# Sums of squares added on VectorE ahead of TensorE, and roots spread from a repeated column

### Which function is being tuned?

```python
def rms_norm(x, g, eps=NORM_EPS):
    xf = x.astype(jnp.float32)
    y = xf * lax.rsqrt(jnp.mean(xf * xf, axis=-1, keepdims=True) + eps)
    return (y * g.astype(jnp.float32)).astype(x.dtype)
...
h = h + memory_cross_attention(...)
h = h + swiglu_ffn(h, ffn_norm[i], ...)
...
h = _rmsnorm(x, norm2_g[l]) * (1.0 + sc2) + sh2
x = x + g2 * _conv_ffn(h, ...)
return _rmsnorm(x, final_g)
```

### Which lines change?

VectorE adds the squares of tiles 1 to 5 to those of tile 0, and TensorE sums that one tile at the end of the job, then tiles 6 and 7. The fillers there change from 6 and 7 to 2 and 6. In all norms the spread takes the column of roots, repeated, as its weights, and the identity as its moving operand; the diagonals are gone.

```diff
+    def square_at(self, t):
+        if not self.n_folded:
+            return self.sq[:, t % self.n_squares, :]
+        return self.sq[:, 1 + (t - 1) % (self.n_squares - 1) if t else 0, :]
+
     def square(self, act, t):
-        if t >= self.n_squares:
+        if self.n_folded:
+            if t >= self.n_squares:
+                act.wait_ge(self.folded, t - self.n_squares + 1)
+        elif t >= self.n_squares:
             act.wait_ge(self.summed, self.tiles(t - self.n_squares + 1))
-        act.activation(self.sq[:, t % self.n_squares, :], self.src(t), ACT.Square).then_inc(self.squared, 1)
+        act.activation(self.square_at(t), self.src(t), ACT.Square).then_inc(self.squared, 1)
+
+    def fold(self, dve, t):
+        dve.wait_ge(self.squared, t + 1)
+        if t >= 2:
+            dve.wait_ge(self.folded, t - 1)
+        total = self.square_at(0)
+        dve.tensor_tensor(total, total, self.square_at(t), ALU.add).then_inc(self.folded, 1)
...
+    def sum_folded(self, pe, bank):
+        pe.wait_ge(self.folded, self.n_folded - 1)
+        self.add_up(pe, 0, bank, True)
...
     def spread_roots(self, pe, bank):
         self.rows = bank
+        pe.wait_ge(self.inverted, self.turn + 1)
         for i in range(ST):
-            pe.wait_ge(self.laid, self.turn * ST + i + 1)
-            m = pe.matmul(bank[:, i * P:(i + 1) * P], self.k.ones, self.diagonal[:, i, :], start=True, stop=True)
+            m = pe.matmul(bank[:, i * P:(i + 1) * P], self.root[:, i:i + 1].to_broadcast([P, P]), self.k.ident, start=True,
+                          stop=True)
         m.then_inc(self.spread, 1)
...
-        inverse_root(dve, link, self.mean, self.root, self.t)
-        for i in range(ST):
-            dve.tensor_scalar(self.diagonal[:, i, :], self.k.ident, self.root[:, i:i + 1], None, ALU.mult).then_inc(self.laid, 1)
+        inverse_root(dve, link, self.mean, self.root, self.t, self.inverted)
...
-        if self.rms and c >= 1 and t == self.job.KT - 2:
-            self.sums(pe, c - 1)
 
     def tensor_end(self, pe):
         if self.rms:
...
-            self.k.keep_busy(pe, free, 6)
-            self.sums(pe, len(self.job.widths) - 1)
+            self.rms.sum_folded(pe, self.sums_bank())
+            self.k.keep_busy(pe, free, 2)
+            for t in range(self.FOLDED, self.rms.T):
+                self.rms.sum(pe, t, self.sums_bank())
             if not self.rms_later:
-                self.k.keep_busy(pe, free, 7)
+                self.k.keep_busy(pe, free, 6)
                 self.rms.spread_roots(pe, self.k.PS[:, q2 % 2 * 4 + 3, :])
                 self.k.keep_busy(pe, free, 8)
...
+        if self.rms:
+            for t in range(max(self.first(c), 1), min(self.first(c + 1), self.FOLDED)):
+                self.rms.fold(dve, t)
+                yield
```

More of the change, by code:

```diff
@@ L562, in __init__, with fold_first @@
         self.mean, self.root, self.t = small[:, 0, :], small[:, 1, :], small[:, 2, :]
-        self.diagonal = k.view(rows_at + S, ST, P)
+        self.n_folded, self.n_sums = 0, T
+    def fold_first(self, n):
+        self.n_folded, self.n_sums = n, self.T - n + 1
     def signals(self, st):
-        (self.squared, self.summed, self.averaged, self.rooted, self.laid, self.spread, self.scaled, self.rounded,
-         self.halved) = st.signals(9)
+        (self.squared, self.summed, self.averaged, self.rooted, self.inverted, self.spread, self.scaled, self.rounded,
+         self.halved, self.folded) = st.signals(10)
     def follow(self, norm, turn):
         self.turn = turn
-        (self.squared, self.summed, self.averaged, self.rooted, self.laid, self.spread, self.scaled, self.rounded,
-         self.halved) = (norm.squared, norm.summed, norm.averaged, norm.rooted, norm.laid, norm.spread, norm.scaled,
+        (self.squared, self.summed, self.averaged, self.rooted, self.inverted, self.spread, self.scaled, self.rounded,
+         self.halved) = (norm.squared, norm.summed, norm.averaged, norm.rooted, norm.inverted, norm.spread, norm.scaled,
                          norm.rounded, norm.halved)
@@ L577, in tiles, with add_up @@
         return self.turn * self.T + t
+    def square_at(self, t):
+        if not self.n_folded:
+            return self.sq[:, t % self.n_squares, :]
+        return self.sq[:, 1 + (t - 1) % (self.n_squares - 1) if t else 0, :]
     def square(self, act, t):
-        if t >= self.n_squares:
+        if self.n_folded:
+            if t >= self.n_squares:
+                act.wait_ge(self.folded, t - self.n_squares + 1)
+        elif t >= self.n_squares:
             act.wait_ge(self.summed, self.tiles(t - self.n_squares + 1))
-        act.activation(self.sq[:, t % self.n_squares, :], self.src(t), ACT.Square).then_inc(self.squared, 1)
-    def sum(self, pe, t, bank):
+        act.activation(self.square_at(t), self.src(t), ACT.Square).then_inc(self.squared, 1)
[5 more added lines that the diff above has]
+        dve.tensor_tensor(total, total, self.square_at(t), ALU.add).then_inc(self.folded, 1)
+    def sum(self, pe, t, bank):
+        pe.wait_ge(self.squared, self.tiles(t + 1))
+        self.add_up(pe, t, bank, t == 0)
+    def sum_folded(self, pe, bank):
+        pe.wait_ge(self.folded, self.n_folded - 1)
+        self.add_up(pe, 0, bank, True)
+    def add_up(self, pe, t, bank, first):
         self.bank = bank
-        pe.wait_ge(self.squared, self.tiles(t + 1))
+        squares = self.square_at(t)
         for i in range(ST):
-            m = pe.matmul(bank[:, i * P:(i + 1) * P], self.sq[:, t % self.n_squares, i * P:(i + 1) * P], self.k.ones,
-                          start=t == 0 and i == 0, stop=t == self.T - 1 and i == ST - 1)
+            m = pe.matmul(bank[:, i * P:(i + 1) * P], squares[:, i * P:(i + 1) * P], self.k.ones,
+                          start=first and i == 0, stop=t == self.T - 1 and i == ST - 1)
         m.then_inc(self.summed, 1)
@@ L630, in roots @@
     def roots(self, dve, link):
-        dve.wait_ge(self.summed, self.tiles(self.T))
+        dve.wait_ge(self.summed, self.turn * self.T + self.n_sums)
         sums = self.bank.rearrange("p (t n) -> p t n", n=P)[:, :, 0]
@@ L693 @@
     RIDES = 6
+    FOLDED = 6
     def __init__(self, k, rms=None, gate=None, after=None, flush=None, ahead=None, rider=None, rms_later=False):
+        if rms:
+            rms.fold_first(self.FOLDED)
         self.k, self.rms, self.gate, self.after, self.flush, self.rms_later = k, rms, gate, after, flush, rms_later
@@ L712, in await_free, with sums_bank @@
             self.rider.await_added(eng, self.RIDES)
-    def sums(self, pe, c):
-        q1 = self.stream.first_chunk(self.job) + 1
+    def sums_bank(self):
         assert self.job.tiles(1) < 4
-        for j in range(self.job.tiles(c)):
-            self.rms.sum(pe, self.first(c) + j, self.k.PS[:, q1 % 2 * 4 + 3, :])
+        return self.k.PS[:, (self.stream.first_chunk(self.job) + 1) % 2 * 4 + 3, :]
     def tensor(self, pe, c, t):
@@ L1713, in vector, with inverse_root, refine_root @@
                 yield
-def inverse_root(dve, link, v, r, t):
+def inverse_root(dve, link, v, r, t, done=None):
     link(dve.reciprocal(r, r))
-    refine_root(dve, link, v, r, t)
-def refine_root(dve, link, v, r, t):
+    refine_root(dve, link, v, r, t, done)
+def refine_root(dve, link, v, r, t, done=None):
     link(dve.scalar_tensor_tensor(out=t, in0=v, scalar=-0.5, in1=r, op0=ALU.mult, op1=ALU.mult))
     link(dve.tensor_tensor(t, t, r, ALU.mult))
-    link(dve.scalar_tensor_tensor(out=r, in0=t, scalar=1.5, in1=r, op0=ALU.add, op1=ALU.mult))
+    ins = dve.scalar_tensor_tensor(out=r, in0=t, scalar=1.5, in1=r, op0=ALU.add, op1=ALU.mult)
+    if done is None:
+        link(ins)
+    else:
+        ins.then_inc(done, 1)
 def norm(k, src, T, group, dst, sq, n_sq, ones, dim, eps=EPS, width=S, gain=None, shift=None, r=None, eps_op=ALU.add):
```

### What does the profiler show before the change?

The page is one execution under the profiler, slowest core; times in us unless marked ns, Lnnn a source line. Parts: engine busy times, 40 slices in busy tenths (PEclk is TensorE's granted clock), DMA queues, the critical chain, the costliest instruction groups (busy, mean ns, idle before and its releaser), DMA issues. The chain is left out here.

```text
span 3661.8 us, 48231 instructions
## 1 busy us (share of the span) xinstructions
PE 3558.5 (97%) x18635; PEld 2985.6 (82%) x18635; DVE 1793.9 (49%) x3390; ACT 1497.3 (41%) x3042; POOL 1440.6 (39%) x1307
## 2 busy tenths in 40 slices
PE   8999999999999999999999999999999999999999
PEld 7778977888878788788888878888888878888887
DVE  4657656453536754535443266444343266444343
ACT  4663234322344544353233245534343245534343
POOL 3221034445434344524544532245544532244543
PEclk9999999999999999999999999999999999999999
DMA  4110012454423022225543221023232221023231
GB/s 121 62 53 1 1 58 87 135 182 150 138 82 104 1 69 81 92 83 184 169 157 110 90 74 42 24 81 104 92 98 87 90 78 39 24 82 103 92 98 52
DMA packets 232830, 317.79 MB, mean 87 GB/s; under 512 B 9909, under 2 KB 149148, under 8 KB 232604
## 3 DMA queue, kind: packets, MB, share of 16 engines
q1 hardware_dynamic: 203206, 261.55, 22.2%
q10 hardware_dynamic: 29398, 53.17, 4.3%
HBM read 312.59 MB, written 2.10 MB: 86 GB/s over the span
## 5 line engine op out<-in xcount | busy, mean ns | idle before, releaser
L330 PE MATMUL banks<-split,split 128*128 128x512 f32 (+2 forms) x11760 | 2683.0, 389 | 19.1 <-ACT split L349 9.3
L330 PEld LDWEIGHTS banks<-split,split 128*128 128x128 f32 x11760 | 2181.2, 188 | 493.3 <-POOL split L353 16.9
L353 POOL TENSOR_TENSOR split<-kept,split 128x512 fp32r<-128x512 f32 (+2 forms) x1162 | 1351.5, 1167 | 1826.9 <-ACT split L349 1824.9
L349 ACT ACTIVATE split<-kept 128x512 fp32r<-128x512 f32 (+2 forms) x1162 | 648.3, 564 | 1543.9 <-PE banks L330 1502.7
L1474 DVE SCALAR_TENSOR_TENSOR work<-banks,kept,work 128x511 f32<-128x511 f32 (+1 forms) x176 | 120.5, 746 | 257.0 <-ACT work L1456 256.3
L810 DVE SCALAR_TENSOR_TENSOR work<-work,kept 128x512 f32<-128x512 f32 x168 | 195.5, 1164 | 6.0
L757 DVE TENSOR_TENSOR kept<-banks,kept 128x512 f32<-128x512 f32 x64 | 40.6, 685 | 264.0 <-PE banks L330 264.0
L759 DVE SCALAR_TENSOR_TENSOR kept<-banks,kept 128x512 f32<-128x512 f32 x48 | 33.3, 746 | 252.5 <-PE banks L330 252.5
L1059 PE MATMUL banks<-work 128*128 128x128 f32 x928 | 136.3, 276 | 0.3
L3154 PE MATMUL banks<-work 128*128 128x128 f32 x1088 | 127.7, 276 | 3.3 <-DVE work L3453 3.3
L506 DVE COPY work<-banks 128x512 f32<-128x512 f32 (+1 forms) x64 | 37.4, 644 | 188.0 <-PE banks L330 188.0
(11 more groups left out here) (406 smaller groups left out, 3187.1 us busy)
## 6 DMA issues: line engine op xcount, KB each, us to landing
work<-in_mod_w ACTq DMA_DIRECT2D x48, 1024.0 KB, 6.2
kept<-in_ffn_w SPq DMA_DIRECT2D x94, 512.0 KB, 4.7
kept<-in_w_up SPq DMA_DIRECT2D x88, 512.0 KB, 4.7
kept<-in_w_in SPq DMA_DIRECT2D x36, 1024.0 KB, 5.0
kept<-in_od_w_in SPq DMA_DIRECT2D x20, 1024.0 KB, 5.1
kept<-in_ffn_w SPq DMA_DIRECT2D x18, 1024.0 KB, 5.2
kept<-in_w_down SPq DMA_DIRECT2D x18, 1024.0 KB, 5.1
kept<-in_ev_w_in SPq DMA_DIRECT2D x8, 1024.0 KB, 5.2
```

The lines of the kernel that those rows point to most:

```text
L330: m = pe.matmul(self.bank(q, j), lhs, rhs, start=t == 0 and i == 0, stop=t == job.KT - 1 and i == 2)
L349: act.activation(self.weights(s, 0), self.source(s), ACT.Copy).then_inc(self.rounded, 1)
L353: pool.tensor_tensor(self.weights(s, 1), self.source(s), self.weights(s, 0), ALU.subtract).then_inc(self.k.slices_split, 1)
```

### What were the times without the change?

| | before |
|---|---|
| median of three runs | 3669.26 us (3664.25 to 3669.68) |
| span of the profiled execution | 3661.8 us |
| TensorE matmul busy | 3558.5 us, 97% |
| VectorE busy | 1793.9 us, 49% |
| ScalarE busy | 1497.3 us, 41% |
| GpSimd busy | 1440.6 us, 39% |
| L588, sums of squares, 872 matmul records | 104.4 us busy, 276 ns each |
| L596, spreading of roots, 136 matmul records | 270 to 377 ns each |

### What was predicted before the run?

The prediction took TensorE, busy for 97% of the span, to bound the kernel where the change acts. Its terms summed to 51.9 + 3.4 - 1 = 54 us off, so 3615 us, with a range of 3604 to 3634 us.

### Did it help?

The edit saved 1.5% of the run time.

The changed kernel takes 3612.16 us (median of four runs, 3609.54 to 3615.27) against 3668.11 us for the kernel before (four runs): a ratio of 0.9851, with a 95% interval of 0.9837 to 0.9865, that is 55.9 us less.

What follows compares the result with a forecast made beforehand.

Steps and rivals of the forecast that it cites:

- TensorE bounds the place, so its cuts come off in full: Weight-matmul stream in ten norms: 24 ones-matmuls go, 3.49 and 1.70 us a norm, 51.9 us for ten.
- The folded sum takes the place of fillers: End of the addition: one tile and two fillers stand for six fillers, 1.43 against 1.50 us, no difference.
- The spread starts 0.34 us earlier in ten norms: Behind the root: the spread can start as the first diagonal did, 0.34 us earlier, 3.4 us for ten norms.
- the seven other norms: Norms outside the ten: the spread mostly stands behind other work, so no gain was counted.
- Five additions of 1.19 us each on VectorE: VectorE: five 128x512 additions come, 5.95 us a norm, mostly hidden in waits of some 14 us between chunks.
- In the two additions of four slices a chunk the folds are tight, 1 us off: Two additions with only four slices a chunk: VectorE's added work is tight there, 1 us taken off in all.
- The way to a slower kernel: the folds hold up GpSimd's split of the weights: Fifty VectorE folds delay GpSimd's split; TensorE waits 50 x 1.31 = 65 us, ending at 3680 us; chance of slower 0.03.

### Why was the prediction right, and where its terms were off?

The main cause is TensorE's own time: in each of ten norms 24 small matmuls, the sums of squares of six tiles, stood between weight matmuls that follow one another without a gap, and they went. Shown: with the change kept and 24 filler matmuls of the same shape put back at those places the kernel took 3663.1 us, against 3612.2 us without them and 3667.2 us before the change. So 50.9 us hang on those matmuls alone. With only the old way of spreading put back it took 3617.7 us, and with the new spread as the only change 3663.6 us: of the 55.9 us the spread is worth 5.6 us by the first of these two times, 3.7 us by the second (whose interval reaches zero), and 3.2 us by the traces, in which the sums are worth 53.9 us.

The forecast of 54 us off was within 2 us of the 55.9 us measured, and a part of this nearness is luck: by the traces its terms were worth 57.1 us, some 3 us more than it added up, and a lower clock of TensorE, which it did not have, took some of that back.

- *TensorE bounds the place, so its cuts come off in full.* This was predicted at 51.9 us for ten norms, from the times between the start of a cut and the next weight matmul (3.49 and 1.70 us). The mechanism held. The size was a little low: chunk to chunk the three additions of the last job came 3.58 and 1.80 us closer together (17.64 to 14.06, 15.40 to 13.60), 5.38 us a norm. The start of a row is a poor mark, as a matmul begins in these rows before the one ahead of it has ended: the weight matmuls ahead of the second cut end at 3641.14, 0.16 us after the cut's row begins, and from there to the cut's own end at 3642.93 it is 1.79 us. The interval between two events behind the cut on another engine is the better measure.
- *The folded sum takes the place of fillers.* This was predicted as no difference (1.43 against 1.50 us). From the last additions to the row of the means it took 3.56 us before and 3.55 us after: right.
- *The spread starts 0.34 us earlier in ten norms.* It starts 0.33 us earlier, and the scaling too. No gain was counted in the seven other norms; that was right: the four behind the state space take 6.35 us from means to scaling in both traces, and the other three 3.08, 4.22 and 2.97 us before, 2.99, 4.23 and 2.98 us after.
- *Five additions of 1.19 us each on VectorE.* This was mis-sized: a fold took 680 to 1258 ns, 695 ns in the median and 889 ns in the mean. The price had been taken from additions of another stage; only 12 of the 50 folds cost so much, those that began 0.03 to 0.11 us behind a split of GpSimd. It did not matter, because nothing waited for the folds: with 4 of 512 columns added, the time was 3614.3 us.
- *In the two additions of four slices a chunk the folds are tight, 1 us off.* This step missed: nothing came off. There the second chunk's additions wait 0.53 us for TensorE and the third's 2.56 us, and the two jobs gave 5.72 and 5.71 us like the eight others:

```profile
632.81 2.48 DVE L783 TENSOR_TENSOR kept<-banks,kept 128x512 f32<-128x512 f32 x4 [12.99 <-PE banks L330]
635.21 2.97 DVE L601 TENSOR_TENSOR work<-work 128x512 f32<-128x512 f32 x3
638.70 1.29 DVE L783 TENSOR_TENSOR kept<-banks,kept 128x512 f32<-128x512 f32 x2 [0.53 <-PE banks L330]
640.09 1.49 DVE L601 TENSOR_TENSOR work<-work 128x512 f32<-128x512 f32 x2
644.14 1.29 DVE L783 TENSOR_TENSOR kept<-banks,kept 128x512 f32<-128x512 f32 x2 [2.56 <-PE banks L330]
```

  The brackets give VectorE's idle time before an instruction and what ended it: as long as VectorE's next addition still waits for TensorE, the folds ahead of it are free. At 1.19 us each the first three would have ended at about 638.8 (635.21 + 3.57), behind the 638.70 at which the tile was there; at 0.99 us (2.97 for three) they ended before it.
- *The way to a slower kernel: the folds hold up GpSimd's split of the weights.* It was there, and too small. Split rows of the same job in the changed kernel, GpSimd:

```profile
633.98 0.75 POOL L353 TENSOR_TENSOR split<-kept,split 128x256 fp32r<-128x256 f32 x1 [1.99 <-ACT split L349]
635.40 1.08 POOL L353 TENSOR_TENSOR split<-kept,split 128x256 fp32r<-128x256 f32 x1 [0.67 <-ACT split L349]
636.75 0.88 POOL L353 TENSOR_TENSOR split<-kept,split 128x256 fp32r<-128x256 f32 x1 [0.26 <-ACT split L349]
638.06 0.74 POOL L353 TENSOR_TENSOR split<-kept,split 128x256 fp32r<-128x256 f32 x1 [0.44 <-ACT split L349]
```

  A split of 0.74 us takes 1.08 and 0.88 us while the folds from 635.21 to 638.18 run, and GpSimd still waits for ScalarE before each of them, so TensorE sees nothing of it. Over the whole execution TensorE's weight matmuls waited 22.9 us for GpSimd's splits after the change and 23.8 us before. The Trainium skill, "GPSIMD Engine Reference", section 1 (Specifications), says that GpSimd's SBUF interfaces are shared with VectorE and are contended by VectorE instructions with two SBUF inputs; the trace agrees, with 0.34 and 0.14 us.

The ten norms give 57.1 us in the two traces, yet the profiled spans differ by 48.5 us. The profiled execution after was the slowest of its four, and the clock took part of the gain back in it. Two timeline rows of the same 42 weight matmuls, of before and then of after:

```profile
2220.05 9.84 PE L330 MATMUL banks<-split,split 128*128 128x512 f32 x42
```

```profile
2192.69 11.38 PE L330 MATMUL banks<-split,split 128*128 128x512 f32 x42
```

The view by stretches shows the granted clock there and at three more places after the change (columns: stretch, its length, busy us of TensorE, its weight loads, VectorE, ScalarE, GpSimd, then the clock, the DMA share, GB/s):

```profile
22.50:25.90 3.40, 3.40 (x20) 3.40 (x20) 0.36 (x3) 1.47 (x2) 0.00 (x0) 0.58 1.09 363
551.50:554.90 3.40, 3.40 (x10) 2.63 (x10) 3.40 (x4) 2.52 (x5) 2.59 (x3) 0.57 0.70 238
1500.40:1503.80 3.40, 3.40 (x10) 2.66 (x10) 3.40 (x3) 2.19 (x4) 2.96 (x3) 0.57 0.80 278
2193.30:2196.70 3.40, 3.40 (x11) 2.65 (x10) 2.47 (x10) 0.42 (x1) 0.67 (x1) 0.57 0.00 0
```

and the places in the kernel before that answer to them:

```profile
20.80:24.20 3.40, 2.79 (x23) 2.67 (x24) 1.84 (x11) 2.67 (x5) 0.00 (x0) 1.00 1.08 369
555.90:559.30 3.40, 3.40 (x15) 2.52 (x14) 3.40 (x4) 2.52 (x5) 2.62 (x3) 1.00 0.78 243
1517.70:1521.10 3.40, 3.40 (x16) 2.49 (x15) 3.40 (x3) 2.19 (x4) 2.97 (x3) 1.00 0.76 273
2220.70:2224.10 3.40, 3.40 (x17) 2.78 (x16) 2.99 (x10) 0.83 (x2) 1.18 (x2) 1.00 0.00 2
```

A mean of 0.57 is the lower level of 1.2 GHz for most of the stretch and 2.4 GHz for the rest. In the last three stretches TensorE does 10 or 11 matmuls where it did 15 to 17; for the 42 matmuls that is 1.54 us more. In both kernels a row of 20 small matmuls (128x8, 2.29 us) ran just ahead of the 42, so what TensorE did there does not by itself tell the two apart. The Trainium skill, "TensorE: Matmul & The Clock Gate", section "What's actually happening", says that the clock has just these two levels, and the trace agrees: a stretch shows 1.00, or a mix with the half. Over the whole execution the mean was 0.994 against 0.997; as an estimate, 3613.3 x 0.006 - 3661.8 x 0.003 = 10.7 us of full clock more were lost, somewhat more than the 8.6 us that the spans lack. The places fit: outside the ten norms the two traces differ by more than 0.1 us only up to the first job (1.3 us), between the first and the second (1.3 us), the third and the fourth (3.0 us), the fourth and the fifth (1.4 us) and the sixth and the seventh (1.5 us), and the four stretches above lie in four of these five. Over all runs of the two kernels the means lie between 0.994 and 0.996 after and 0.995 and 0.997 before, so in the medians there is less of it.

The change itself seems to make the lower level more frequent. The twelve runs of the three kernels without matmuls at those places (the changed kernel, the one with the old spread, the one with short folds) had mean clocks of 0.994 to 0.996, 0.9951 on average; the 39 runs of the three kernels with sums or fillers there had 0.995 to 0.997, 0.9962 on average, and the one with fillers put back differs from the changed kernel in nothing else. Outside the ten norms the profiles of the former three took 8.4 to 8.6 us longer than that of the kernel before, those of the kernel with fillers put back and of the one with the new spread alone 3.3 and 3.8 us. How the missing matmuls bring this about is not shown.

### What carries over to other kernels?

Where one engine runs without gaps, count what it does besides its main work, even in pieces of 4 us: here each piece came off in full, as another engine that waited anyway could do it. Read the free time of that other engine from the idle time in front of its next instruction at the tightest place, not from its share of busy time. To see whether a removed piece was the cause, put back idle work of the same length and nothing else.

### What was not expected?

- A trace row's share of busy time says little of small matmuls: the sums' records lasted 276 ns each on average, but 32 of them took 3.73 us, 117 ns each. The Trainium skill, "Perfetto Trace Analysis", section "Identifying the Most-Contended Engine", says that matmul busy time is a bad measure of the distance to the roofline because matmuls are pipelined; the trace agrees, since the 48.5 us of span that went left TensorE's share at 97%.
- The spread brought its 0.32 us even behind seven fillers: in the kernel with the new spread alone the spread started 0.22 us sooner (4.92 us after the additions, 5.14 before) and the scaling 0.32 us sooner. The other 0.10 us lies in the spread's own row (1.06 us against 1.16 us), and not in the diagonals, as the row takes 1.16 us in the changed kernel too, which has none. In the single records, the second matmul of the spread starts 0.21 us after the first where TensorE had stopped for the root, before the change and after it, and 0.11 us after it, as all later ones do, where the seventh filler ran on into the spread.
- The fold and GpSimd's split hold each other up, and the one that begins second pays. In the last job the first fold (3570.87) began 0.11 us behind a split: the fold took 1.18 us and the split its usual 0.74 us. In the job at 632.81 the first fold (635.21) began 0.19 us ahead of a split (635.40): the fold took 0.68 us and the split 1.08 us. With folds of 4 columns, which else took 0.16 us, one that began 0.11 us behind a split took 0.65 us and ended 0.02 us behind the split: it seems to wait for the split's end.
